# Low-rank sums of decay and rate in RWKV: one product over 128 rows with zeros, or two over 64 rows

**Trace summary.** How to read it: one execution, slowest core, us unless ns; L and a number is a source line. 1 busy time by engine, 2 the same in 40 slices (tenths; PEclk the granted TensorE clock), 3 DMA queues, 4 the chain that set the end, 5 groups by cost and what they waited for, 6 DMA issues and landing times. The chain is left out here.

```text
span 4619.3 us, 86678 instructions
## 1 busy us (share of the span) xinstructions
PE 4330.8 (94%) x40017; PEld 2712.7 (59%) x40017; DVE 1375.1 (30%) x2899; ACT 539.1 (12%) x1016; POOL 139.0 (3%) x259
## 2 busy tenths in 40 slices
PE   5999999999999999799999979999986999999995
PEld 2677878787777778577777764554442333333331
DVE  1133342525242433234454451111032111111112
ACT  1022211212112222101110010000020000000001
POOL 0000000000000000100000000000000000000000
PEclk8999999999999999999999989999997999999997
DMA  9221111111121211221212108774138999999997
GB/s 355 59 60 33 51 44 42 54 37 47 37 61 33 63 33 50 73 58 48 59 50 56 39 22 271 267 253 153 64 138 330 382 390 388 390 402 390 388 391 288
DMA packets 414653, 733.08 MB, mean 159 GB/s; under 512 B 16270, under 2 KB 259284, under 8 KB 391380
## 3 DMA queue, kind: packets, MB, share of 16 engines
q1 hardware_dynamic: 405364, 686.12, 41.5%
q0 software_dynamic: 8928, 41.43, 3.2%
HBM read 686.59 MB, written 40.89 MB: 157 GB/s over the span
## 5 line engine op out<-in xcount | busy, mean ns | idle before, releaser
L531 PE MATMUL psR<-hT,slot 128*128 128x320 f32 x3584 | 980.6, 434 | 6.2 <-PEq L347 6.2
L531 PEld LDWEIGHTS psR<-hT,slot 128*128 128x128 f32 x3584 | 680.2, 190 | 288.5 <-issue 8.7
L1016 PE MATMUL psH<-hT,slot 128*128 128x320 f32 x1536 | 424.5, 435 | 18.6 <-PEq L54 18.6
L1016 PEld LDWEIGHTS psH<-hT,slot 128*128 128x128 f32 x1536 | 289.7, 191 | 133.8 <-issue 21.1
L545 PE MATMUL psR<-X 64*64 64x64 f32 x8960 | 286.1, 219 | 9.4 <-ACT X L734 3.8
L545 PEld LDWEIGHTS psR<-X 64*64 64x64 f32 x8960 | 272.3, 135 | 25.6 <-ACT X L734 10.0
L1016 PE MATMUL psH<-hT,whg 128*128 128x320 f32 x1024 | 282.7, 432 | 0.0
L1295 PE MATMUL psM<-branches,slot 128*128 128x512 f32 x512 | 265.3, 600 | 8.2 <-PEq L54 8.2
L1016 PEld LDWEIGHTS psH<-hT,whg 128*128 128x128 f32 x1024 | 192.5, 190 | 76.6
L841 DVE TENSOR_TENSOR X<-X,psR 128x256 f32<-128x256 f32 (+1 forms) x240 | 90.5, 377 | 383.9 <-PE psR L545 381.9
L1889 DVE SCALAR_TENSOR_TENSOR slot<-slot,psE 128x512 f32<-128x512 f32 (+1 forms) x32 | 16.3, 550 | 583.3 <-ACT slot L1849 583.3
(11 more groups left out here) (363 smaller groups left out, 4937.0 us busy)
## 6 DMA issues: line engine op xcount, KB each, us to landing
slot<-in_w_in SPq DMA_DIRECT2D x83, 1024.0 KB, 6.0
hT<-in_ada_w SPq DMA_DIRECT2D x64, 1024.0 KB, 8.5
hT<-in_moe_w_gate SPq DMA_DIRECT2D x48, 1024.0 KB, 19.6
branches<-in_moe_w_up SPq DMA_DIRECT2D x48, 1024.0 KB, 18.7
mergedT<-in_moe_w_gate SPq DMA_DIRECT2D x45, 1024.0 KB, 21.0
mergedT<-in_moe_w_down SPq DMA_DIRECT2D x40, 1024.0 KB, 19.6
hT<-in_moe_w_down SPq DMA_DIRECT2D x40, 1024.0 KB, 20.9
branches<-in_moe_w_down SPq DMA_DIRECT2D x40, 1024.0 KB, 23.9
```

Source lines behind the costliest of these rows:

```text
L531: mm = nc.tensor.matmul(ps[:, 2 * (n % 2) + h, 0:HALF], w[n % SLOTS][:, k, :], S["hT"][:, k, h * HALF:(h + 1) * HALF], start=(k == 0), sto ...
L1016: mm = nc.tensor.matmul(ps[:, b + h, 0:HALF], w[i][:, k, :], S["hT"][:, k, h * HALF:(h + 1) * HALF], start=(k == 0), stop=(k == KT - 1))
```

**Timings so far.**

| what | us |
|---|---|
| median of 3 runs | 4621.05 (4620.35 to 4628.77) |
| the profiled execution's own time | 4621.05 |
| span of that execution in the profile | 4619.3 |
| TensorE busy over the span | 4330.8 (94%) |
| one RWKV round, 447.60 to 659.00: TensorE busy | 207.26 of 211.40 |
| in it, 447.60 to 459.00: TensorE / VectorE / ScalarE busy | 11.40 / 8.09 / 5.57 of 11.40 |
| in it, 465.00 to 506.00: TensorE / VectorE busy | 41.00 / 23.52 of 41.00 |
| in it, 600.00 to 650.00 (scan): TensorE / VectorE busy | 46.81 / 16.51 of 50.00 |
| granted TensorE clock in all these stretches | 1.00 |

**Task.**

```python
...
    r, k, v, wd_f, wd_b, ad_f, ad_b, gd = jnp.split(pr, cuts, axis=-1)
...
    for d, (wd, ad, s0) in enumerate(((wd_f, ad_f, s0_f), (wd_b, ad_b, s0_b))):
        w_log = -jax.nn.softplus(-(p['rw_w0'][d] + jnp.tanh(wd) @ p['rw_w2'][d])) - 0.5
        decay = jnp.exp(-jnp.exp(w_log))
        a = jax.nn.sigmoid(p['rw_a0'][d] + ad @ p['rw_a2'][d])
        kd = k * (1.0 + (a - 1.0) * p['rw_k_a'])
        ins = (heads(r), heads(decay), heads(kd), heads(v), kk, heads(a))
...
        s_fin, yd = _rwkv7_scan(s0, *ins)
...
    g = jax.nn.sigmoid(gd) @ p['rw_g2']
    out = (y + bonus.reshape(B, T, RW_DIM)) * g
```

**Patch.** The weight tiles of decay and rate lose their second copy and the zeros around it: one 128 x 128 tile holds the forward direction's 64 rows above the backward direction's. A matmul now takes 64 rows of weights and 64 rows of `lora`. The two steps of a round are no longer the two directions: step 0 does the forward decay and the backward rate, step 1 the backward decay and the forward rate, and in each step the matmuls alternate between partitions 0 to 63 and 64 to 127 and between the banks of decay (4, 5) and of rate (6, 7). The first two fills of a round have 8 projection matmuls and not 6, the third 76 and not 80. ScalarE and VectorE follow the new order, the memory set to zero by GpSimd and the wait for it are gone.

```diff
--- before.py
+++ after.py
@@ -338,8 +338,8 @@
     g2 = S["lw"][:, r % 2]
     for j, name in enumerate(("rw_w2", "rw_a2")):
         for d in range(2):
-            sp.dma_start(g2[L * d:L * d + L, j, d, :], I[name][0, d][:, r * P:(r + 1) * P]).then_inc(S["lw_in"][r % 2], 16)
-    sp.dma_start(g2[:, 2, 0, :], I["rw_g2"][0][:, r * P:(r + 1) * P]).then_inc(S["lw_in"][r % 2], 16)
+            sp.dma_start(g2[L * d:L * d + L, j, :], I[name][0, d][:, r * P:(r + 1) * P]).then_inc(S["lw_in"][r % 2], 16)
+    sp.dma_start(g2[:, 2, :], I["rw_g2"][0][:, r * P:(r + 1) * P]).then_inc(S["lw_in"][r % 2], 16)
 
 
 def stage_lora(nc, I, S):
@@ -351,8 +351,8 @@
         raw = sb("rawlora", [P, 3, T])
         cl = sb("clora", [P, 3])
         ps = ctx.enter_context(nc.psum_tensor("psL", [P, 8, 512], F32))
-        s_p, s_raw, s_v, s_mix, s_th, s_z, s_out = map(sg, (
-            "lora_projected", "lora_raw", "lora_vec", "lora_mixed", "lora_tanh", "lora_zeroed", "lora_rows"))
+        s_p, s_raw, s_v, s_mix, s_th = map(sg, (
+            "lora_projected", "lora_raw", "lora_vec", "lora_mixed", "lora_tanh"))
         block = ctx.enter_context(nc.Block())
         lora = S["lora"]
 
@@ -363,13 +363,7 @@
                 sp.dma_start(w[i][:, :, :], I["w_in"][0].rearrange("(k p) n -> p k n", p=P)[:, :, i * RW_DIM:i * RW_DIM + P])\
                     .then_inc(S["rw_in"][i], 16)
                 if i == 0:
-                    sp.wait_ge(s_z, 1)
                     lora_weights(sp, I, S, 0)
-
-        @block.gpsimd
-        def _(pool):
-            nc.gpsimd.memset(S["lw"][:, :, :, :, :], 0.0).then_inc(s_z, 1)
-            pool.wait_ge(s_z, 1)
 
         @block.tensor
         def _(pe):
@@ -641,12 +635,16 @@
                 if r:
                     W("round_done", r)
                     W("ln_root", r)
-                for d in both:
-                    if d:
+                for step in both:
+                    if step:
                         W("lora_taken", 4 * r + 2)
-                    sums(g2[r % 2][:, 0, d, :], lora[:, 0, :], 4)
-                    sums(g2[r % 2][:, 1, d, :], lora[:, 1, :], 6).then_inc(sem("lora_sums"), 1)
-                    fill(6)
+                    for h in range(2):
+                        for m in range(2):
+                            q = slice(L * (m ^ step), L * (m ^ step) + L)
+                            mm = nc.tensor.matmul(ps[:, 4 + 2 * m + h, 0:HALF], g2[r % 2][q, m, :], lora[q, m, h * HALF:(h + 1) * HALF],
+                                                  start=True, stop=True)
+                    mm.then_inc(sem("lora_sums"), 1)
+                    fill(8)
                 W("lora_taken", 4 * r + 4)
                 W("kk_squares", r + 1)
                 sums(blockones, t3[:, :], 4).then_inc(sem("kk_sums"), 1)
@@ -654,7 +652,7 @@
                 for c in range(NCH):
                     mm = heads(ps[:, 6 + c // 8, (c % 8) * L:(c % 8 + 1) * L], mix[:, 2, c * L:(c + 1) * L], ci)
                 mm.then_inc(sem("v_turned"), 1)
-                fill(80)
+                fill(76)
                 W("v_taken", r + 1)
                 W("kk_max", r + 1)
                 for d in both:
@@ -673,7 +671,7 @@
                 sums(blockones, ysum[:, :], 6).then_inc(sem("mean_sums"), 1)
                 fill(8)
                 W("bonus_ready", r + 1)
-                sums(g2[r % 2][:, 2, 0, :], lora[:, 2, :], 4).then_inc(sem("gate_sums"), 1)
+                sums(g2[r % 2][:, 2, :], lora[:, 2, :], 4).then_inc(sem("gate_sums"), 1)
                 W("y_centred", r + 1)
                 W("y_squares", r + 1)
                 sums(blockones, t2[:, :], 6).then_inc(sem("var_sums"), 1)
@@ -701,9 +699,10 @@
             for r in range(PAIRS):
                 last = r == PAIRS - 1
                 W("derived", r + 1)
-                for d in both:
-                    W("lora_sums", 2 * r + d + 1)
+                for step in both:
+                    W("lora_sums", 2 * r + step + 1)
                     for m in range(2):
+                        d = m ^ step
                         A(as_halves(lor[:, d, m, :]), half_view(ps, 4 + 2 * m), ACT.Tanh, scale=0.5, bias=dp[:, 3 + 2 * m + d:4 + 2 * m + d])\
                             .then_inc(sem("lora_taken"), 1)
                 W("kk_raw", r + 1)
@@ -785,7 +784,7 @@
                 link(V.reciprocal(t4[:, :], t4[:, :]))
                 link(V.tensor_tensor(kk[:, :], kk[:, :], t4[:, :], ALU.mult))
                 for d in both:
-                    W("lora_taken", 4 * r + 2 * d + 2)
+                    W("lora_taken", 4 * r + 3 + (1 - d))
                     l1, l2 = lor[:, d, 0, :], lor[:, d, 1, :]
                     V.tensor_scalar(l1, l1, -0.5 * DECAY_SCALE, -0.5 * DECAY_SCALE, ALU.mult, ALU.add).then_inc(sem("vector_line"), 1)
                     line[0] += 1
@@ -2010,7 +2009,7 @@
         with nc.sbuf_tensor("hT", [P, KT, T], F32) as hT, nc.sbuf_tensor("slot0", [P, KT, P], F32) as w0,\
                 nc.sbuf_tensor("slot1", [P, KT, P], F32) as w1, nc.sbuf_tensor("slot2", [P, KT, P], F32) as w2:
             S["hT"], S["slots"] = hT, [w0, w1, w2]
-            with nc.sbuf_tensor("lora", [P, 3, T], F32) as lora, nc.sbuf_tensor("lw", [P, 2, 3, 2, P], F32) as lw:
+            with nc.sbuf_tensor("lora", [P, 3, T], F32) as lora, nc.sbuf_tensor("lw", [P, 2, 3, P], F32) as lw:
                 S["lora"], S["lw"] = lora, lw
                 with cleared_semaphores(nc):
                     stage_modulation(nc, I, S)
```

**Estimate beforehand.** TensorE was taken to bound the RWKV rounds; 3 x 0.273 = 0.82 us saved a step, with 16 steps in eight rounds, gives 13.1 us. Predicted 4608 us, 8 in 10 between 4602 and 4616.

**After the run.** The edit hardly moved the run time (-0.22%).

The changed kernel takes 4612.03 us (median, 4606.97 to 4616.21), the kernel before 4621.41 us on the same chips (4617.76 to 4628.77). The ratio is 0.9978 with a 95% interval of 0.9973 to 0.9984, so the change saves 9.4 us, between 7.4 and 12.5. The forecast was 4608 us, 4602 to 4616.

A forecast was written before the change was run, and what follows sets the result against it.

The forecast's parts named there:

- TensorE is the bound in the rounds: RWKV rounds: TensorE is busy 207.26 of 211.40 us, so work taken off it shortens the round while the next wait has slack.
- VectorE's new order of waits: RWKV rounds: the new order costs nothing; later waits have 10 us or more of slack.
- two products on different row halves run at a time: Low-rank sums: row halves on separate banks overlap, as expected from the 64-row, 64-column pairs on opposite corners.
- a step of eight records takes five record times: Low-rank sums: about five record times and not four, saving 3 x 0.273 = 0.82 us a step.
- leaving the 128-row products and coming back costs nothing: Around each low-rank step: the prediction named no passage cost; nothing was subtracted from its 0.82 us a step.
- The size: Whole kernel: 0.82 us a step, 16 steps in eight rounds, 13.1 us saved; 4608 us predicted.
- the larger fills cover ScalarE: RWKV rounds: eight moved projection matmuls (4.4 us) cover ScalarE's table load and two tanhs.
- The zero fill: Memory set to zero by GpSimd in the kernel before: off the path.
- The way to the other side: Low-rank sums: halves do not overlap, weight load shows, 3 us more give 4624 us; slower was given 0.03.
- the 0.05 us of weight load supposed at each matmul: Low-rank sums, if halves do not overlap: an estimated 0.05 us shows at each of the 64 matmuls, 3 us more.

**Why the prediction was right, and what it missed.**

The kernel got faster because the two row halves of TensorE (rows 0 to 63 and 64 to 127) work at the same time. The profile shows each matmul as two records, and a step is four matmuls of the low-rank sums, eight records. The low-rank sums of decay and rate were products over 128 rows, half of them zeros; eight records of them took 2.15 us. As products over 64 rows that use both halves they take 1.48 us, 16 times in the kernel. By the trace that saves 16 x 0.68 = 10.8 us; the kernel became 9.4 us faster (7.4 to 12.5). The number that shows the cause: with all four products of a step put on one row half (which leaves the other half's rows out of the sums), and number, shape, banks and places of the matmuls kept, the kernel took 4629.2 us, against 4612.0 us with both halves and 4621.2 us before the change. Fewer weight rows and no zeros are worth nothing by themselves.

Point by point:

- **That TensorE is the bound in the rounds, so that its time comes off the total: right.** A round became 1.42 us shorter (211.83 to 210.40 us), the two steps give 1.36 of it, and no wait took it back, VectorE's new order of waits included. In one round, the factors from VectorE that TensorE needs after the third fill were ready 24 us early before (480.5 against 504.5 us) and 22 us early now (482.6 against 504.4 us). From the first low-rank record to the HGRN stage it is 10.3 us less.
- **That two products on different row halves run at a time, as the 64-row, 64-column pairs did: right.** The records start in pairs, 0.27 us apart, eight in 1.35 us including the last one's latency, as long as four on one half alone take (1.34 us, with a projection matmul put between the two matmuls of one half and the two of the other; the kernel then took 4638.1 us).
- **That a step of eight records takes five record times, since both records of one half come first in the program: wrong.** It takes four. With both matmuls of one half ahead of both of the other, the kernel took 4611.0 us, the same, so within such a stretch the other half does not wait for its turn in the program. For the time, the alternation in the diff is not needed. The Trainium skill ("TensorE: Matmul & The Clock Gate", section "The mechanism") states that matmuls start and end strictly in the program's order. That would have made the run ordered by half slower than the changed kernel, since the second half could begin only with the fourth record of the first; the measurement differs, and it decides here.
- **That leaving the 128-row products and coming back costs nothing: wrong, this term was missing from the sum.** It is 0.40 us a time: about 0.1 us more ahead of the first 64-row pair, 0.1 after it, and the same twice on the way back. With one projection matmul put between the pairs, so that each step passes twice, the steps lay 6.18 us apart and not 5.78, and the kernel took 4616.5 us. The term could have been looked up: in the profile before, the passage to the 64-row, 64-column pairs that turn `v` and back shows about 0.3 us of the same kind (0.37 us between starts where 0.27 is usual, and on the way back 0.16 where 0.06 is usual and 0.37 where 0.27 is). By the Trainium skill ("TensorEngine Tiling (Array Packing)", section "Key Properties"), changing the tiling mode drains the engine while changing the tile does not; the trace agrees that only the passages between forms show extra time (between the pairs inside the stretch it is the usual 0.27 us), and gives it as 0.40 us out and back.
- **The size: near, and partly by luck.** The two misses are of opposite sign and partly cancel: one record time more saved (0.27 us), one passage more paid (0.40 us). The forecast was 3 x 0.273 = 0.82 us a step; in fact it is 4 x 0.269 - 0.40 = 0.68 us. A record time is 0.269 us by the starts in the trace and not 0.273, which changes little. Over 16 steps that is 10.8 us and not 13.1, 2.3 us of the 4 us between the forecast of 4608 and the 4612.0 measured; 0.4 us more is that the kernel before took 4621.4 us and not 4621.05. What is left between the 10.8 and the 9.4 us measured, 1.4 us, is within the interval and has no cause shown. The eighth round, whose length scattered between 181.5 and 183.1 us over six profiles, may hold part of it; that wasn't tested.
- **That the larger fills cover ScalarE and the place of the fills is not on the path: right in the main.** The kernel before with the new fills (8, 8 and 76 projection matmuls) alone took 4621.7 us, and its rounds were as long as before (211.82 and 211.83 us). With the old fills in the changed kernel TensorE waited about 0.1 us in a round for the squares of kk, and the rounds were 0.18 us longer, about 1.2 us over the first seven by the trace; the time (4612.75 us) does not show it.
- **The zero fill was off the path: nothing contradicts it.** It wasn't tried alone; in two profiles with it the rounds began at 236.1 and 236.5 us, in six without it between 236.6 and 238.9 us.
- **The way to the other side**, halves that do not overlap, did not come true. Where I brought it about, by using one half alone, the time was 4629.2 us and not the 4624 us given for it: eight record times are the same as before the change, and the passages of 0.40 us come on top, 16 x 0.40 = 6.4 us of the 8.0 measured. No run shows the 0.05 us of weight load supposed at each matmul: within that stretch, after the first two, the records start 0.27 us apart, as the full ones do.

**What to carry to other kernels.**

In this kernel, work over 64 rows gained only where the same uninterrupted stretch also had work for the other 64 rows; the order within the stretch did not matter. On one half alone it lost 8 us against the padding with zeros. Count what a stretch costs as the longer half's records plus a fixed passage out of the full form and back (0.40 us here), so that stretches are worth making long and few: here each step saves four record times (1.08 us) and pays 0.40 us. To price it, read the spacing of starts across the change of form in the trace, not busy times: the busy time of these products fell by 15.6 us, the kernel's time by 9.4.

**What the runs showed of the hardware that I had not expected.**

- The records of the two row halves run together even where the program has four records of one half ahead of the other's first: eight take 1.28 us to the next full record in either order, starting in pairs. Two records of one half never started as a pair when that half was alone, so a pair has one record of each half.
- A passage between 128-row products and 64-row products and back costs 0.40 us, spread over four spacings of 0.36 to 0.38 us where 0.27 is usual; with two passages in a step it was twice that.
- Four records on one half took as long (1.34 us) as eight on both (1.35 us), and eight on one half 2.42 us: a half left idle cannot be seen in TensorE's busy share, which is full in all three.
